# Gated networks with three pairs of steps as Strassen-Winograd products

### Which function is being tuned?

```python
def swiglu(x, w_gate, w_up, w_down):
    return (silu(x @ w_gate) * (x @ w_up)) @ w_down

for layer in range(2):
    f = swiglu(rms_norm_2(x, g[0]), w_gate[layer, 0], w_up[layer, 0], w_down[layer, 0])
    x = x + 0.5 * rms_norm_2(f, g[1])
    ...  # mixer
    f = swiglu(rms_norm_2(x, g[4]), w_gate[layer, 1], w_up[layer, 1], w_down[layer, 1])
    x = x + 0.5 * rms_norm_2(f, g[5])
```

### What was edited?

In each gated network the steps 2 and 3, 5 and 6, 8 and 9 are done as pairs; steps 0, 1, 4, 7 and 10 stay single. The gate and up products of a pair are a product of 2x2 blocks (two tiles of tokens by two halves of the inputs; two halves of the inputs by two steps), made of seven block products of 12 matmuls instead of eight, in Winograd's form of Strassen's scheme. VectorE makes the sums of the inputs (`x_sums`, once a network) and of the weights (`weight_sums`, `last_weight_sum`, for each pair; three of the four are made in place in the ring). ScalarE and VectorE split three of the sums into high and low parts, through one buffer `sum_hi`. VectorE joins the products from PSUM (`joined`). Ring slots that hold sums are given back to the transfers only after the product that reads them. Some counters of the sparse step before are folded into shared ones, and the gain row of a network is loaded later; those lines are left out here.

```diff
+PAIRS = (2, 5, 8)
...
+        x_raw, x_sum = tiles(sm1[:, 0:KD * T], KD), H[:, :, :].rearrange("p k t -> p (k t)").rearrange("p (i k t) -> p i k t", i=4, k=4)
+        xs_lo = f_hi[:, :, :].rearrange("p t n -> p (t n)").rearrange("p (i k t) -> p i k t", i=4, k=4)
+        w_sum, w_sum_lo = F[:, :, :].rearrange("p t n -> p (t n)"), y_2[:, :, :].rearrange("p a n -> p (a n)")
+        m_1, c_12, c_22, c_21 = (sm1[:, 512 * n:512 * n + 512] for n in range(4))
+
+        FFNS = ["ffn0", "ffn1", "ffn2", "ffn3"]
+        PAIR_DVE = ["t1", "t3", "t2", "t4", "t2_lo", "u2", "t4_lo", "u3", "c21", "t1_lo", "w", "c12", "c22"]
+        FFN_DVE = ["x_raw", "s1", "s2", "s3", "s4"] + [f"{step}_0" for step in PAIR_DVE[:3]] + ["s_lo"] + [f"{step}_0" for step in PAIR_DVE[3:]] \
+            + [f"{step}_{i}" for i in range(1, len(PAIRS)) for step in PAIR_DVE]
+        FFN_ACT = ["s_hi"] + [f"{step}_{i}" for i in range(len(PAIRS)) for step in ("t2_hi", "m1", "t4_hi", "t1_hi")]
+        FFN_PE = [f"{step}_{i}" for i in range(len(PAIRS)) for step in ("m6", "m7", "m4", "m5")]
+
+        def ffn_at(steps, name, step):
+
+            return SPARSE_STEPS + FFNS.index(name) * len(steps) + steps.index(step) + 1
+
+        def pair_units(name, s):
+
+            a = D_UNITS[name] + place_A(name, s)
+            return a, a + 1, a + 3, a + 4
...
+        for name in FFNS:
+            for i, s in enumerate(PAIRS):
+                b11, b21, _, _ = pair_units(name, s)
+                RELEASE[b11] = ("ffn_pe", ffn_at(FFN_PE, name, f"m6_{i}"))
+                RELEASE[b21] = ("ffn_pe", ffn_at(FFN_PE, name, f"m4_{i}"))
...
                 act.wait_ge(S(f"unit{unit % RING}"), 16 * (unit // RING + 1))
+                if name in FFNS and (n - 2) % 3 == 0 and (n - 2) // 3 in PAIRS:
+                    act.wait_ge(S("ffn_dve"), ffn_at(FFN_DVE, name, f"t2_{PAIRS.index((n - 2) // 3)}"))
                 if PREV[unit] is not None:
                     act.wait_ge(S("unit_used"), PREV[unit] + 1)
...
+                def pair_ahead(i, s):
+                    if i == 0:
+                        act.wait_ge(S("ffn_dve"), ffn_at(FFN_DVE, name, "s4"))
+                        act.activation(xs_hi[:, :, :, :], x_sum, ACT.Copy).then_inc(S("ffn_act"), 1)
+                    else:
+                        act.wait_ge(S("ffn_pe"), ffn_at(FFN_PE, name, f"m5_{i - 1}"))
+                    act.wait_ge(S("ffn_dve"), ffn_at(FFN_DVE, name, f"t2_{i}"))
+                    act.activation(sum_hi[:, :], ring[:, pair_units(name, s)[0] % RING, :], ACT.Copy).then_inc(S("ffn_act"), 1)
+
+                def pair(i, s):
+                    b11, b21, _, _ = pair_units(name, s)
+                    act.wait_ge(S("unit_used"), b11 + 1)
+                    act.activation(m_1, bank[4][:, :], ACT.Copy).then_inc(S("ffn_act"), 1)
+                    hid_in(s - 1, range(0, 2))
+                    split_at(3 * s + 3)
+                    act.wait_ge(S("ffn_dve"), ffn_at(FFN_DVE, name, f"t4_{i}"))
+                    act.wait_ge(S("ffn_pe"), ffn_at(FFN_PE, name, f"m6_{i}"))
+                    act.activation(sum_hi[:, :], ring[:, b21 % RING, :], ACT.Copy).then_inc(S("ffn_act"), 1)
+                    act.wait_ge(S("unit_used"), b21 + 1)
+                    silu_of(bank[4], 0)
+                    split_at(3 * s + 4)
+                    act.wait_ge(S("ffn_pe"), ffn_at(FFN_PE, name, f"m4_{i}"))
+                    act.activation(sum_hi[:, :], w_sum, ACT.Copy).then_inc(S("ffn_act"), 1)
+                    act.wait_ge(S("ffn_dve"), ffn_at(FFN_DVE, name, f"c21_{i}"))
+                    silu_of(c_21, 1)
+                    split_at(3 * s + 5)
+                    hid_in(s, range(0, 2))
+                    split_at(3 * s + 6)
+                    for t, c in enumerate((c_12, c_22)):
+                        act.wait_ge(S("ffn_dve"), ffn_at(FFN_DVE, name, f"c{t + 1}2_{i}"))
+                        silu_of(c, t)
+                    split_at(3 * s + 7)
+                    split_at(3 * s + 8)
...
                 for s in range(1, last):
+                    if s in PAIRS:
+                        pair(PAIRS.index(s), s)
+                    if s in PAIRS or s - 1 in PAIRS:
+                        continue
                     silu(s, 0)
                     hid_in(s - 1, range(0, 2))
+                    if s + 1 in PAIRS:
+                        pair_ahead(PAIRS.index(s + 1), s + 1)
                     split_at(3 * s + 3)
                     silu(s, 1)
...
+                def x_sums():
+                    dve.tensor_tensor(x_raw, h_hi[:, :, :].bitcast(FP32), h_lo[:, :, :].bitcast(FP32), ALU.add).then_inc(S("ffn_dve"), 1)
+                    own("x_raw")
+                    a11, a12, a21 = x_raw[:, 0:4, 0:P], x_raw[:, 4:8, 0:P], x_raw[:, 0:4, P:T]
+                    a22 = x_raw[:, 4:8, P:T]
+                    dve.tensor_tensor(x_sum[:, 0], a21, a22, ALU.add).then_inc(S("ffn_dve"), 1)
+                    own("s1")
+                    dve.tensor_tensor(x_sum[:, 1], x_sum[:, 0], a11, ALU.subtract).then_inc(S("ffn_dve"), 1)
+                    dve.tensor_tensor(x_sum[:, 2], a11, a21, ALU.subtract).then_inc(S("ffn_dve"), 1)
+                    own("s2")
+                    dve.tensor_tensor(x_sum[:, 3], a12, x_sum[:, 1], ALU.subtract).then_inc(S("ffn_dve"), 1)
+
+                def weight_sums(i, s):
+                    b11, b21, b12, b22 = pair_units(name, s)
+                    raw = [ring[:, b % RING, :] for b in (b11, b21, b12, b22)]
+                    if i:
+                        dve.wait_ge(S("ffn_pe"), ffn_at(FFN_PE, name, f"m5_{i - 1}"))
+                    dve.wait_ge(S(f"unit{b12 % RING}"), 16 * (b12 // RING + 1))
+                    dve.tensor_tensor(w_sum, raw[2], raw[0], ALU.subtract).then_inc(S("ffn_dve"), 1)
+                    dve.wait_ge(S(f"unit{b22 % RING}"), 16 * (b22 // RING + 1))
+                    dve.tensor_tensor(raw[2], raw[3], raw[2], ALU.subtract).then_inc(S("ffn_dve"), 1)
+                    own(f"t3_{i}")
+                    dve.tensor_tensor(raw[0], raw[2], raw[0], ALU.add).then_inc(S("ffn_dve"), 1)
+
+                def last_weight_sum(i, s):
+                    b11, b21, _, _ = pair_units(name, s)
+                    own(f"t2_{i}")
+                    dve.tensor_tensor(ring[:, b21 % RING, :], ring[:, b21 % RING, :], ring[:, b11 % RING, :], ALU.subtract)\
+                       .then_inc(S("ffn_dve"), 1)
+
+                def sum_left(step, dst, src):
+                    dve.wait_ge(S("ffn_act"), ffn_at(FFN_ACT, name, step))
+                    dve.tensor_tensor(dst, src, sum_hi[:, :].bitcast(FP32), ALU.subtract).then_inc(S("ffn_dve"), 1)
+
+                def ring_left(step, unit):
+                    sum_left(step, ring_lo[:, unit % RING, :], ring[:, unit % RING, :])
+
+                def x_left():
+                    dve.wait_ge(S("ffn_act"), ffn_at(FFN_ACT, name, "s_hi"))
+                    dve.tensor_tensor(xs_lo, x_sum, xs_hi[:, :, :, :].bitcast(FP32), ALU.subtract).then_inc(S("ffn_dve"), 1)
+
+                def joined(dst, ps, more):
+                    dve.tensor_tensor(dst, ps[:, :], more, ALU.add).then_inc(S("ffn_dve"), 1)
+
+                def pair(i, s):
+                    b11, b21, _, b22 = pair_units(name, s)
+                    hid_left(s - 1, range(0, 2))
+                    dve.wait_ge(S("ffn_act"), ffn_at(FFN_ACT, name, f"m1_{i}"))
+                    dve.wait_ge(S("ffn_pe"), ffn_at(FFN_PE, name, f"m6_{i}"))
+                    joined(c_12, bank[7], m_1)
+                    split_at(3 * s + 3)
+                    hid_made(s, 0)
+                    ring_left(f"t4_hi_{i}", b21)
+                    dve.wait_ge(S("ffn_pe"), ffn_at(FFN_PE, name, f"m7_{i}"))
+                    joined(c_22, bank[7], m_1)
+                    split_at(3 * s + 4)
+                    dve.wait_ge(S("ffn_pe"), ffn_at(FFN_PE, name, f"m4_{i}"))
+                    joined(c_21, bank[7], m_1)
+                    sum_left(f"t1_hi_{i}", w_sum_lo, w_sum)
+                    hid_made(s, 1, c_21)
+                    dve.wait_ge(S("unit_used"), b22 + 1)
+                    own(f"u2_{i}")
+                    joined(c_12, bank[4], c_12)
+                    hid_left(s, range(0, 2))
+                    split_at(3 * s + 5)
+                    dve.wait_ge(S("ffn_pe"), ffn_at(FFN_PE, name, f"m5_{i}"))
+                    own(f"w_{i}")
+                    joined(c_12, bank[5], c_12)
+                    joined(c_22, bank[5], c_22)
+                    hid_made(s + 1, 0, c_12)
+                    split_at(3 * s + 6)
+                    hid_made(s + 1, 1, c_22)
+                    split_at(3 * s + 7)
+                    split_at(3 * s + 8)
+                    if s + 3 in PAIRS:
+                        weight_sums(i + 1, s + 3)
...
                 hid_made(0, 0)
                 split(name, 3)
                 split_at(4)
                 hid_made(0, 1)
                 split_at(5)
+                x_sums()
```

(101 more changed lines are left out.)

### What does the profiler show before the change?

One profiled execution on the slowest core, in us unless ns is written; L12 is line 12 of the kernel. 1 busy time (PEld: TensorE's weight loads), 2 busy tenths in 40 slices (PEclk: granted clock), 3 DMA queues, 4 the chain that ended last, 5 costly groups with the idle time before them and its releaser, 6 DMA issues.

```text
span 1795.2 us, 25189 instructions
## 1 busy us (share of the span) xinstructions
PE 1768.8 (99%) x10410; PEld 1499.9 (84%) x10410; DVE 1215.8 (68%) x1518; ACT 940.7 (52%) x1170; POOL 58.2 (3%) x98
## 2 busy tenths in 40 slices
PE   8999999999999999999999999999999999999998
PEld 8998898888887887888898988888888878888887
DVE  5349877788898898555498776455655467875554
ACT  5346653577767776444452355444544356654443
POOL 0040000000000001000000000000100010010000
PEclk9999999999999999999999999999999999999999
DMA  9343344699999897655342016554654544146550
GB/s 382 118 165 137 119 145 153 243 354 348 347 350 355 332 375 278 233 190 185 118 160 99 26 69 270 201 188 178 220 185 168 210 148 184 68 158 229 189 186 24
DMA packets 51379, 363.01 MB, mean 202 GB/s; under 512 B 5697, under 2 KB 5825, under 8 KB 8642
## 3 DMA queue, kind: packets, MB, share of 16 engines
q1 hardware_dynamic: 50976, 359.24, 53.6%
q10 hardware_dynamic: 290, 2.17, 0.3%
HBM read 360.34 MB, written 1.05 MB: 201 GB/s over the span
## 4 chain that ended last, share of the span: by engine, by line
PE 89%; DVE 7%; ACT 2%; issue 1%; POOL 0%; DMA 0%; DVEq 0%; POOLq 0%; ACTq 0%
PE bank L2683 8%; PE bank L3241 8%; PE bank L3243 8%; PE bank L3242 8%; PE bank L3266 4%; PE bank L3268 4%; PE bank L3267 4%; PE bank L3095 3%; PE bank L3097 3%; PE bank L3096 3%; PE bank L2741 3%; PE bank L3112 2%; PE bank L3114 2%; PE bank L3113 2%; DVE w_a L1633 2%; PE bank L2902 2%
## 5 line engine op out<-in xcount | busy, mean ns | idle before, releaser
L1633 DVE TENSOR_TENSOR w_a<-ring,w_a 128x2048 fp32r<-128x2048 f32 x220 | 501.5, 2290 | 266.8 <-ACT w_a L955 266.1
L955 ACT ACTIVATE w_a<-ring 128x2048 fp32r<-128x2048 f32 x219 | 416.4, 1913 | 176.8 <-PE bank L3268 90.1
L1633 DVE TENSOR_TENSOR w_b<-ring,w_b 128x2048 fp32r<-128x2048 f32 x63 | 144.2, 2289 | 72.3 <-ACT w_b L955 72.2
L3241 PE MATMUL bank<-w_a,h 128*128 128x512 f32 x464 | 183.4, 395 | 0.5 <-DVE w_a L1633 0.5
L3243 PE MATMUL bank<-w_a,h 128*128 128x512 f32 x464 | 181.0, 390 | 0.0
L3242 PE MATMUL bank<-w_a,h 128*128 128x512 f32 x464 | 180.7, 389 | 0.0
L955 ACT ACTIVATE w_b<-ring 128x2048 fp32r<-128x2048 f32 x63 | 120.5, 1913 | 51.6 <-PE bank L3268 27.8
L2683 PE MATMUL bank<-h,w_a 128*128 128x256 f32 x1040 | 137.3, 285 | 1.0 <-DVE ring_lo L1738 1.0
L1349 ACT ACTIVATE sil<-bank,tiny 128x256 f32<-128x256 f32 x88 | 41.7, 474 | 174.2 <-PE bank L3243 174.2
L2683 PEld LDWEIGHTS bank<-h,w_a 128*128 128x128 f32 x1040 | 128.8, 191 | 4.1 <-issue 3.0
L3266 PE MATMUL bank<-w_a,hid 128*128 128x512 f32 x280 | 109.8, 392 | 0.0
(11 more groups left out here) (590 smaller groups left out, 3509.8 us busy)
## 6 DMA issues: line engine op xcount, KB each, us to landing
ring<-in_stream SPq DMA_DIRECT2D x330, 1024.0 KB, 4.9
G<-in_gains SPq DMA_DIRECT2D x14, 512.0 KB, 6.5
cmp_area<-in_cmp_w ACTq DMA_DIRECT2D x1, 2048.0 KB, 11.3
sm<-in_small SPq DMA_DIRECT2D x1, 1582.0 KB, 12.1
con<-in_consts SPq DMA_DIRECT2D x1, 1032.0 KB, 16.1
X<-in_x SPq DMA_DIRECT2D x2, 512.0 KB, 4.2
out_x<-X SPq DMA_DIRECT2D x4, 256.0 KB, 2.0
sm<-in_small SPq DMA_DIRECT2D x1, 730.5 KB, 22.7
```

What stands on the lines that cost most here:

```text
L955: act.activation(w_slot(unit)[:, 0, :], ring[:, unit % RING, :], ACT.Copy).then_inc(S("w_hi"), 1)
L1633: dve.tensor_tensor(w_slot(unit)[:, 1, :], ring[:, unit % RING, :], w_slot(unit)[:, 0, :].bitcast(FP32), ALU.subtract).then_inc(S("w_lo"), 1)
L3241: pe.matmul(bank[4 + t][:, :], x_hi, w[0][:, k, :], start=first, stop=False)
```

### What were the times without the change?

| what | value |
|---|---|
| median of 3 runs | 1797.9 us (1796.94 to 1798.59) |
| profiled execution | 1797.02 us, span 1795.2 us |
| TensorE (PE) busy | 1768.8 us, 99% |
| VectorE (DVE) busy | 1215.8 us, 68% |
| ScalarE (ACT) busy | 940.7 us, 52% |
| chain that ended last | PE 89%, DVE 7%, ACT 2% |
| granted TensorE clock | 0.999 |

### What was expected?

TensorE bounds the gated networks, and VectorE becomes the limit around the pairs. Each network loses 13.2 us in waits and saves 8.2 us, so four networks end 20 us later: 1817 us, range 1786 to 1838.

### What happened to the run time?

The edit cost 3.3% of the run time.

The changed kernel takes 1856.08 us (1854.73 to 1858.77), the kernel before 1797.99 us: a ratio of 1.0326, with an interval from 1.0308 to 1.0343. It is 58 us slower. The profiled execution has a span of 1857.0 us, against 1795.2 us.

A forecast was written before the change was run, and what follows sets the result against it.

The forecast's parts named there:

- VectorE becomes the limit: Around the pairs: a pair and the following single step hold 45.5 us of VectorE work in 47.7 us of TensorE work.
- Its prices: VectorE's added work per pair: seven weight sums and splits of 2.29 us, six joins of 0.7 us, about 20 us.
- The wait ahead of the first pair: At step 0's down product in each network: hidden tile ready after 15.8 us, TensorE there at 11.3, 4.5 us stall.
- The further 1.7 us: Inside each network's first pair: some 1.7 us more of waiting before its second and third products.
- The half clock behind a wait: TensorE's matmuls after a stall: the prediction had no term for a lower clock there.
- The stretches between pairs: Ahead of each later pair: about 1.8 us wait at the down product and 1.7 us inside the pair.
- the ring: Weight slots around the pairs: VectorE waits for slots that come free late; named without a size.
- The product saved: Gate and up products: each pair drops 12 matmuls, 2.72 us; twelve pairs make 32.7 us, all on the path.
- The other side: VectorE's added work fits its idle time after the first pair; only 6.2 us per network lost, 1790 us; faster 0.24.

### Why the prediction had the direction right and the size wrong

**The main cause, as measured.** The change is 58 us slower because VectorE's sums of weights stand, in its order, ahead of the low half of the hidden tile that TensorE waits for, and because VectorE's work in its order, with its waits for loads and copies, takes longer in these stretches than TensorE's. TensorE stood still for 59.3 us in twelve such waits. With the weight sums taken out (64 of 2048 columns left), and every other operation, product and transfer kept, the kernel took 1783.3 us; with them 1856.1 us. The order alone was not at fault: with the weight sums moved behind that low half, TensorE waited 55.2 us at the next transpose instead, and the kernel took 1874.4 us in a single execution. The loss has two parts: with only the first pair of each network the kernel took 1831.7 us, 33 us over before, so the two later pairs add 25 us. When the first three sums of a pair were made from units already loaded, 21.5 us went (1834.6 us), nearly all of it between the pairs. Net of the products saved, the prediction had 14 us for the first pairs and 6 us for the later ones.

**VectorE becomes the limit: right.** The prediction put 45.5 us of VectorE work into a pair and a single step; the trace has 44 to 46 us. Its prices held: the large sums took 2.28 to 2.29 us and the joins 0.69 us. The Trainium skill, "VectorE: DVE Perf Modes", section "The TRN2 errata — SBUF-src ops pay a fixed extra latency per instruction", has 2291 and 691 ns for a float32 tensor-tensor add of 2048 and of 512 elements; the trace agrees, with 2.29 us for the weight sums and 0.69 us for the input sums of 512 elements.

**The wait ahead of the first pair: right place, mis-sized, and the first step that failed.** The prediction had the hidden tile's low half ready 15.8 us after step 0's products and TensorE there at 11.3 us, a wait of 4.5 us. TensorE came about as foretold: in the kernel before it took 11.4 us from the end of these products to the down product (1615.35 to 1626.70). But VectorE makes two splits (4.49 us) before it starts step 0's last gated product, so its 15.3 us for that product, one more split, the sums and the low half began 4.4 us later than the prediction had it: the low half was ready after 19.7 us. The trace of the kernel before already has this delay (from 1615.35 to 1619.73). The four waits took 8.0 us each on average, 14 us more in all. The further 1.7 us foretold inside each first pair did not come.

**The half clock behind a wait: a term put at nothing.** Behind its long wait TensorE ran for some 4 us at half the clock (1.2 GHz granted instead of 2.4). In the kernel with only the first pairs this took some 8.6 us, most of the 10.9 us that the four saved products should have given. No run took the half clock away there, so what would have come of it is not shown.

**The stretches between pairs: the ring was left out, the second step that failed.** The prediction counted 3.5 us of waits in a stretch of 47.7 us of TensorE work, 51.2 us together. With the late loads out of the way the stretch takes 51.1 us. With them it takes 53.7 us: a slot is freed only when a split is done, its 1 MB unit lands up to 6.9 us later, and VectorE stands still before it can sum. The diff says that four units have to be in a ring of five at once; the prediction named slots that come free late and gave them no price. Taken out, they gave back some 2.5 us in each of eight stretches, 20.4 us. That TensorE's waits in a stretch did add up to 3.5 us is luck: nearly all of it lay at the down product, where 1.8 us were foretold, and next to none inside the pair, and the stretch was longer all the same.

**The product saved: nearly right.** Twelve matmuls were put at 2.72 us. With the sums left out and TensorE busy throughout, a stretch was 2.35 us shorter than three steps before (48.05 against 50.40 us), because the matmuls of a pair's products start 0.233 us apart instead of 0.227. The whole kernel was then 15.3 us faster, with 7.3 us of waits left.

**The other side: fell.** The strongest other outcome was that only the first pair costs anything, with 1790 us. The first pair did cost more than was set down for it, and the later pairs cost 25 us instead of paying.

**A second loss that was none in the whole change: the clock.** The changed kernel runs at the half clock for 68 us within its networks, in the waits and behind them, and half of that, 34 us, looked like a second loss. With useless matmuls in the waits the mean granted clock went from 0.981 to 0.998 and the time only from 1856.1 to 1852.0 us. The stretches from pair to pair then took 53.3 us, and another wait for VectorE grew from 1.0 to 12.1 us. Where VectorE set the pace, the clock of TensorE, which waited for it, was worth little.
